# The residual moved into the shared expert's rows, and the closing layer norm divided among three engines

### What is the reference?

```python
def layer_norm(x, g, b):
    mu = jnp.mean(x, axis=-1, keepdims=True)
    var = jnp.mean(jnp.square(x - mu), axis=-1, keepdims=True)
    return (x - mu) * lax.rsqrt(var + 1e-5) * g + b

def moe_ffn(h, ...):
    ...
    routed = routed_experts(t, idx, wts, w_gate, w_up, w_down)   # 8 of 64 experts a token
    shared = swiglu(t, w_sh_gate, w_sh_up, w_sh_down)
    return (routed + shared).reshape(shp)

def decoder_layer(x, ...):
    ...
    x = layer_norm(DEEPNORM_ALPHA * x + mix, ln1_g, ln1_b)       # x1 in the kernel
    ffn = moe_ffn(x, ...)
    x = layer_norm(DEEPNORM_ALPHA * x + ffn, ln2_g, ln2_b)       # the last stage
```

### What does the change do?

The shared expert's rows are no longer copied out of PSUM by ScalarE and VectorE, a half each: VectorE writes both halves as `ALPHA * x1 + y` for the 16 full tiles, with x1 loaded into `x_own`. The routed experts' results are added to that in DRAM as before. The phase `combine` is gone; its work stands at the end of the block of `experts`. There, VectorE takes a tile's statistics, reciprocal and coefficients and multiplies by `ln_g`, ScalarE does the square root and the scaling and shift, GpSimd adds `ln_b`, and three buffers hold the sums. The last, short tile gets its residual there. Seven semaphores of the first phase are made earlier, and a range of semaphores is cleared at the start of the decode attention, where one more instruction stands on SyncE.

```diff
@@ decode_attention, SyncE
             sp.dma_start(table[:], ...).then_inc(table_in, 16)
+            sp.sem_clear(range(g.passed.num + 1, k_in[0].num))
             sp.wait_ge(zeroed, 3)
@@ experts, SyncE
+            def own_rows(n):
+                sp.dma_start(x_own[:], g.x1[ds(n * P, P), :]).then_inc(own_in, 16)
+            own_rows(0)
             next_gu(0, 0)
             store(0)
+            own_rows(1)
             with sp.Fori(1, SH - 1) as n:
                 store(n)
+                own_rows(n + 1)
+            sp.dma_start(ln_g[:], g.ln2_g[0].partition_broadcast(P)).then_inc(ln_in, 16)
+            sp.dma_start(ln_b[:], g.ln2_b[0].partition_broadcast(P)).then_inc(ln_in, 16)
...
+            def sum_rows(t):
+                wait(sp, finished, t - 2)
+                for half in range(2):
+                    sp.dma_start(acc[t % 3][0:rows_of(t), half * 512:(half + 1) * 512],
+                                 g.y[half][t * P:t * P + rows_of(t), :]).then_inc(sum_in[t % 3], 16)
+            sp.wait_ge(all_added, 1)
+            for t in range(3):
+                sum_rows(t)
+            for t in range(TT):
+                sp.wait_ge(finished, t + 1)
+                sp.dma_start(g.y_prompt[t * P:(t + 1) * P, :] if t < QT else g.y_sample,
+                             fin[t % 2][0:rows_of(t), :]).then_inc(out_stored[t % 2], 16)
+                if t + 3 < TT:
+                    sum_rows(t + 3)
@@ experts, GpSimd, after the last scatter has landed
+            pool.sem_inc(all_added, 1)
+            pool.wait_ge(ln_in, 32)
+            for t in range(TT):
+                pool.wait_ge(scaled, t + 1)
+                wait(pool, out_stored[t % 2], 16 * (t // 2))
+                n = rows_of(t)
+                nc.gpsimd.tensor_tensor(fin[t % 2][0:n, :], acc[t % 3][0:n, :], ln_b[0:n, :], ALU.add
+                                        ).then_inc(finished, 1)
@@ experts, ScalarE
-                if m is None:
-                    wait(act, y_out, n * 32)
-                    nc.scalar.copy(y[0][:], y_ps[0][:]).then_inc(y_act, 1)
...
+            for t in range(TT + 1):
+                if t < TT:
+                    n, u = rows_of(t), t % 3
+                    act.wait_ge(moments, t + 1)
+                    nc.scalar.activation(rs[0:n, u, 0:1], mv[0:n, u, 1:2], ACT.Sqrt, bias=eps[0:n, :]).then_inc(root, 1)
+                if t:
+                    n, u = rows_of(t - 1), (t - 1) % 3
+                    act.wait_ge(coef, t)
+                    nc.scalar.activation(acc[u][0:n, :], acc[u][0:n, :], ACT.Identity, bias=rs[0:n, u, 2:3],
+                                         scale=rs[0:n, u, 1:2]).then_inc(normed, 1)
@@ experts, VectorE
             def keep_y(n, m):
                 if m is None:
-                    wait(dve, y_out, n * 32)
-                    nc.vector.tensor_copy(y[1][:], y_ps[1][:]).then_inc(y_dve, 1)
+                    held(dve, own_in, n * 16 + 16, g.passed)
+                    for half, kept in ((0, y_act), (1, y_dve)):
+                        dve.wait_ge(downed, n * 2 + (half + 1))
+                        if half == 0:
+                            wait(dve, y_out, n * 32)
+                        nc.vector.scalar_tensor_tensor(
+                            out=y[half][:], in0=x_own[:, half * 512:(half + 1) * 512], scalar=ALPHA, in1=y_ps[half][:],
+                            op0=ALU.mult, op1=ALU.add).then_inc(kept, 1)
...
+            def statistics(t):
+                n, u = rows_of(t), t % 3
+                dve.wait_ge(sum_in[u], 32 * (t // 3 + 1))
...
+                for half in range(2):
+                    ins = nc.vector.bn_stats(st[0:n, u, half * 6:(half + 1) * 6],
+                                             acc[u][0:n, half * 512:(half + 1) * 512])
+                ins.then_inc(stats_done, 1)
+                dve.wait_ge(stats_done, t + 1)
+                nc.vector.bn_aggr(mv[0:n, u, :], st[0:n, u, :]).then_inc(moments, 1)
+
+            def coefficients(t):
+                n, u = rows_of(t), t % 3
+                dve.wait_ge(root, t + 1)
+                nc.vector.reciprocal(rs[0:n, u, 1:2], rs[0:n, u, 0:1]).then_inc(inverse, 1)
+                dve.wait_ge(inverse, t + 1)
+                nc.vector.scalar_tensor_tensor(out=rs[0:n, u, 2:3], in0=mv[0:n, u, 0:1], scalar=-1.0,
+                                               in1=rs[0:n, u, 1:2], op0=ALU.mult, op1=ALU.mult).then_inc(coef, 1)
+
+            def scale_rows(t):
+                n, u = rows_of(t), t % 3
+                dve.wait_ge(normed, t + 1)
+                nc.vector.tensor_tensor(acc[u][0:n, :], acc[u][0:n, :], ln_g[0:n, :], ALU.mult).then_inc(scaled, 1)
+            for t in range(TT + 2):
+                if t < TT:
+                    statistics(t)
+                if 1 <= t <= TT:
+                    coefficients(t - 1)
+                if t >= 2:
+                    scale_rows(t - 2)
-def combine(nc, g):
...
```

More of the change, by code:

```diff
@@ L119, in in_projection @@
         bank = [ctx.enter_context(nc.psum_tensor(f"p1_bank{b}", [P, 512], F32)) for b in range(8)]
+        last_out, conv_out, stored0, stored1, rows_out0, rows_out1, parts_out = sems(
+            nc, ctx, "last_out", "conv_out", "feat_stored0", "feat_stored1", "rows_out0", "rows_out1", "parts_out")
         (small_in, state_turned, state_kept, zeroed, x_zeroed, xt_ready, xt_act, xt_dve, w_in0, w_in1,
-         acc_ready, feat_ready, glu_ready, last_turned, last_kept, last_out, conv_step, conv_out, stored0,
-         stored1, rows_ps, rows_ready, rows_out0, rows_out1, tail_out, high_ready, low_ready, parts_out) = sems(
+         acc_ready, feat_ready, glu_ready, last_turned, last_kept, conv_step, rows_ps, rows_ready, tail_out, high_ready,
+         low_ready) = sems(
             nc, ctx, "small_in", "state_turned", "state_kept", "units_zeroed", "x_zeroed",
             "xt_ready", "xt_act", "xt_dve", "w_in0", "w_in1", "acc_ready", "feat_ready", "glu_ready", "last_turned",
-            "last_kept", "last_out", "conv_step", "conv_out", "feat_stored0", "feat_stored1", "rows_ps",
-            "rows_ready", "rows_out0", "rows_out1", "tail_out", "high_ready", "low_ready", "parts_out")
+            "last_kept", "conv_step", "rows_ps", "rows_ready", "tail_out", "high_ready", "low_ready")
         w_arrived = (w_in0, w_in1)
@@ L1473, in experts @@
         y = [sb(f"y_rows{half}", [P, 512]) for half in range(2)]
+        x_own = sb("x_own_rows", [P, D])
+        ln_g, ln_b = sb("ln2_g", [P, D]), sb("ln2_b", [P, D])
+        acc, fin = [sb(f"y_sum{u}", [P, D]) for u in range(3)], [sb(f"y_tile{u}", [P, D]) for u in range(2)]
+        st, mv, rs = sb("l2_stats", [P, 3, 12]), sb("l2_meanvar", [P, 3, 2]), sb("l2_rstd", [P, 3, 3])
+        eps = sb("eps2", [P, 1])
+        own_in, ln_in, eps_ready, all_added, tail_added, stats_done, moments, root, inverse, coef, normed, scaled, finished = sems(
+            nc, ctx, "x_own_in", "ln2_in", "eps2_ready", "all_added", "tail_added", "stats_done", "moments", "l2_root",
+            "l2_inverse", "l2_coef", "l2_normed", "l2_scaled", "l2_finished")
+        sum_in = sems(nc, ctx, *[f"y_sum_in{u}" for u in range(3)])
+        out_stored = sems(nc, ctx, *[f"y_out_stored{u}" for u in range(2)])
+        rows_of = lambda t: P if t < QT else TAIL
         bank = lambda n: ctx.enter_context(nc.psum_tensor(n, [P, 512], F32))
@@ L1570, in _ @@
             pair(E // 2 - 1, 0)
+            def sum_rows(t):
[12 more added lines that the diff above has]
+                    sum_rows(t + 3)
+            sp.wait_ge(out_stored[0], 16 * (TT // 2 + 1))
+            sp.wait_ge(out_stored[1], 16 * (TT // 2))
         @block.gpsimd
@@ L1698, in keep_y @@
                 act.wait_ge(downed, n * 2 + 1)
-                if m is None:
-                    wait(act, y_out, n * 32)
-                    nc.scalar.copy(y[0][:], y_ps[0][:]).then_inc(y_act, 1)
[L1702 to L1706, removed]
+                act.wait_ge(y_out, 32 * (SH - 1))
+                held(act, y_added[0], m * 16, g.passed)
+                nc.scalar.activation(y[0][:], y_ps[0][:], ACT.Copy,
+                                     scale=index[:].bitcast(F32)[:, ds(n, 1), 1]).then_inc(y_act, 1)
             def begin(e, u, i, first, last):
@@ L1718, in body @@
                 turned(n + 1)
-                if not isinstance(n, int) or n:
+                if m is not None:
                     keep_y(n - 1, m)
@@ L1727, in _ @@
             keep_y(last + (SH - 1), last)
+            act.wait_ge(eps_ready, 1)
+            for t in range(TT + 1):
[8 more added lines that the diff above has]
+                                         scale=rs[0:n, u, 1:2]).then_inc(normed, 1)
         @block.vector
@@ L1748, in keep_y @@
             def keep_y(n, m):
-                dve.wait_ge(downed, n * 2 + 2)
                 if m is None:
-                    wait(dve, y_out, n * 32)
-                    nc.vector.tensor_copy(y[1][:], y_ps[1][:]).then_inc(y_dve, 1)
```

(23 more changed lines are left out.)

### What does the profiler show before the change?

How to read it: one execution, slowest core, us unless ns; L and a number is a source line. 1 busy time by engine, 2 the same in 40 slices (tenths; PEclk the granted TensorE clock), 3 DMA queues, 4 the chain that set the end, 5 groups by cost and what they waited for, 6 DMA issues and landing times. The chain is left out here.

```text
span 4406.8 us, 68669 instructions
## 1 busy us (share of the span) xinstructions
PE 3781.5 (86%) x20727; PEld 2487.4 (56%) x20729; DVE 2218.8 (50%) x4209; ACT 1567.3 (36%) x3225; POOL 1214.7 (28%) x1019
## 2 busy tenths in 40 slices
PE   7999995888699888868882879999999999999960
PEld 4444444666566665534441656667666676677640
DVE  1701995777555554446655234444444443434538
ACT  1011113666445444333331224433434333433420
POOL 0012200000133333300002754444444444444430
PEclk9999997999899998978886999999999999999985
DMA  3013426330399999932214249987888876877956
GB/s 109 17 48 121 154 64 164 77 78 11 124 407 397 389 406 373 372 116 64 65 54 131 91 132 256 282 247 185 224 214 244 246 190 157 239 169 189 269 131 215
DMA packets 362775, 817.67 MB, mean 186 GB/s; under 512 B 32488, under 2 KB 212072, under 8 KB 327270
## 3 DMA queue, kind: packets, MB, share of 16 engines
q0 software_dynamic: 121760, 487.71, 36.3%
q1 hardware_dynamic: 240846, 327.71, 23.5%
HBM read 659.59 MB, written 156.10 MB: 185 GB/s over the span
## 5 line engine op out<-in xcount | busy, mean ns | idle before, releaser
L1588 POOL DMA_INDIRECT y_s<-y_rows,scatter_now x322 | 543.9, 1689 | 419.2 <-DVE scatter_now L1757 231.9
L1647 PE MATMUL y_ps<-down_w,hiddenT 128*128 (+1 forms) x1416 | 638.5, 594 | 1.3 <-DVE y_rows L1758 1.3
L1656 PE MATMUL gate_up_ps<-gu_high,x_highT 128*128 128x512 f32 x1416 | 574.1, 405 | 31.0 <-DVE x_lowT L1739 23.2
L198 PE MATMUL p_bank<-xT,wcol 128*128 128x512 f32 (+1 forms) x1600 | 592.9, 531 | 2.5 <-ACT rows L300 1.1
L1658 PE MATMUL gate_up_ps<-gu_high,x_lowT 128*128 128x512 f32 x1416 | 557.6, 394 | 0.0
L1657 PE MATMUL gate_up_ps<-gu_low,x_highT 128*128 128x512 f32 x1416 | 556.5, 393 | 0.0
L198 PEld LDWEIGHTS p_bank<-xT,wcol 128*128 128x128 f32 x1600 | 279.1, 191 | 299.3 <-issue 296.8
L1647 PEld LDWEIGHTS y_ps<-down_w,hiddenT 128*128 128x128 f32 x1416 | 255.5, 190 | 257.0 <-issue 256.4
L1745 DVE TENSOR_TENSOR gu_low<-gu_raw,gu_high 128x1024 fp32r<-128x1024 f32 x260 | 301.1, 1221 | 111.3 <-ACT gu_high L1695 107.5
L1580 POOL DMA_INDIRECT x_rows<-x_s,gather_now x179 | 179.8, 1004 | 582.9 <-DVE gather_now L1733 515.8
L1767 DVE TENSOR_TENSOR hidden<-silu_gate,gate_up_ps 128x256 f32<-128x256 f32 x177 | 74.2, 419 | 517.0 <-ACT silu_gate L1717 517.0
(11 more groups left out here) (268 smaller groups left out, 5394.5 us busy)
## 6 DMA issues: line engine op xcount, KB each, us to landing
gu_raw<-in_w_gate_dram SPq DMA_DIRECT2D x64, 1024.0 KB, 12.1
gu_raw<-in_w_up_dram SPq DMA_DIRECT2D x64, 1024.0 KB, 15.9
down_w<-in_w_down_dram SPq DMA_DIRECT2D x64, 1024.0 KB, 7.0
wcol<-in_w_in_dram SPq DMA_DIRECT2D x20, 512.0 KB, 3.9
x_s<-x SPq DMA_DIRECT2D x17, 512.0 KB, 2.8
out_dram<-rows POOLq DMA_DIRECT2D x8, 1024.0 KB, 7.7
x_res<-in_x_prompt_dram SPq DMA_DIRECT2D x16, 512.0 KB, 3.5
y_s<-y_rows SPq DMA_DIRECT2D x32, 256.0 KB, 2.0
```

The lines of the kernel that those rows point to most:

```text
L198: mm = nc.tensor.matmul(bank[c][:, 0:n], wcol[u][:, k, :], xT[:, k, s:s + n], start=(k == 0), stop=(k == KT - 1))
L1588: pool.indirect_dma_start(out=g.y[half], out_offset=bass.IndirectOffsetOnAxis(ap=to[half][:], axis=0), in_=y[half][:], in_offset=None, com ...
L1647: mm = nc.tensor.matmul(y_ps[half][:], hT[:, k, :], down[:, w(half, k)], start=(k == 0), stop=(k == F // P - 1))
L1656: nc.tensor.matmul(out, x_high[:, k, :], both(gu_high, k), start=(k == 0), stop=False)
```

### What were the times without the change?

| | |
|---|---|
| median of 3 runs | 4392.95 us |
| the profiled execution: span | 4406.8 us |
| busy: TensorE, VectorE, ScalarE, GpSimd | 3781.5, 2218.8, 1567.3, 1214.7 us |
| last scattering DMA of the experts starts | 4269.18 us |
| first issue of the last phase (SyncE) | 4278.55 us |
| first and last large VectorE operation of the last phase start | 4287.09 and 4402.22 us |
| window 4310 to 4407: VectorE busy, DMA share, moved | 83.70 of 97 us, 0.62, 212 GB/s |

### What was expected?

With no load running ahead, each last-stage turn was taken as a full round of 10.6 to 11 us; a start near 4280, thirteen rounds of 10.8 and the end gave 45 us more: from a 4393 median, 4437 us, range 4408 to 4462.

### What happened to the run time?

Slower: a run takes 0.8% more time than it did.

The changed kernel takes 4431.06 us (median of 5 runs, 4421.79 to 4443.81), the kernel before 4399.3 us beside it: a ratio of 1.008, with a 95% interval of 1.0054 to 1.0106. It is slower by 32 us.

What follows compares the result with a forecast made beforehand.

Steps and rivals of the forecast that it cites:

- The round trip: Last stage: statistics, product, GpSimd's addition, store and next load run in series each turn, 10.6 to 11 us against 6.9.
- Merge and coefficients: Last stage, VectorE after the statistics: about 0.45 us for the merge and about 0.45 for the coefficients in each round.
- The store and load together: Last stage, 1 MB store and load: 0.93 us from store's issue to load's, 4.1 to land, 5.0 together.
- The sooner start: Start of the last stage: dropping the barrier between two blocks starts it some 7 us sooner, near 4280.
- The end: After thirteen rounds to 4436: last tiles, GpSimd's last additions and the store lead to about 4452.
- The residual in the shared expert's blocks: Shared expert's blocks: VectorE keeps both halves and one load is added; VectorE idles there, so nothing is counted.
- The way to be wrong: Last stage: loads about 2.5 us, GpSimd adds in 1.2, round near 8, about 4400; faster 0.06, within 0.5% 0.14.

### Why was the prediction right, and where its terms were off?

**The main cause.** The change made the closing layer norm a chain in which no load runs ahead. VectorE multiplies a tile two turns after taking its statistics, and only three buffers exist, so each load waits until the tile three ahead of it is wholly done, and the next statistics wait for that load. In the changed kernel VectorE stood waiting for a load in 14 turns, 96.8 us in all; a tile took 9.8 us, against 6.78 before. With nothing changed but six buffers in place of three, the kernel took 4338.14 us, 1.1% less than the kernel before, where three take 4431.06, 0.8% more. With four buffers it took 4358.85, with five 4344.59. With three buffers kept, but each tile multiplied one turn sooner, it took 4389.09, no different from the kernel before.

**The round trip, forecast at 10.6 to 11 us.** The forecast was that a tile's statistics, product, addition on GpSimd, store and the load that follows stand in series in every turn. It was this step that carried it, and it held in kind. In one turn of the trace it reads: 1.67 us from the statistics to the product, 1.30 to GpSimd's start, 2.36 for its addition and the hand-over to SyncE, and 4.34 from the store's issue to the load's landing, 9.67 in all. Thirteen turns, from 4296.25 to 4423.53, averaged 9.79. Two terms had been set too high. Merge and coefficients were put at 0.9 us behind the statistics and took 0.4, since the square root of the tile before is long done. The store and load together were put at 5.0 us: 0.93 from the store's issue to the load's and 4.1 for the load to land, as in the kernel before. In the changed kernel the load's issue came 0.39 us behind the store's and the load landed 3.8 to 4.5 us after that, so that together they took 4.1 to 4.9. Why the kernel before had 0.93 there no run shows. These two made 13 x (10.8 - 9.79) = 13 us of the 14 by which the forecast of +45 us exceeded the 31.0 that the stretch from the last scatter to the end really grew.

**How near the number came.** 4437 us was forecast and 4431.06 measured, but some of that is luck: the forecast added 44 us to a median of 4392.95, and the change added 32 us to a median of 4399.3.

**The sooner start, forecast at 7 us from the barrier alone.** From the last scatter to the first operation of the stage it was 17.9 us before and 8.3 after, 9.6 us saved. Of that, 4.6 us is the first issue coming sooner after the last scatter, where the barrier is gone; 1.35 is that no issues for the scales, the shifts and x1 stand ahead of the sums; and 3.6 is that the first sums reach VectorE 3.56 us after their issue in place of 7.19, with fewer transfers ahead of them. The rest of that stretch took 160.3 us instead of 119.7. What was lost there less what was saved at the start, 40.6 - 9.6, is the 31.0. The end was forecast at 16 us behind the last round and took 18.4.

**The residual in the shared expert's blocks, forecast as costless.** Nearly so. With the residual move alone, these blocks took 194.5 us against 192.2, and the stretch from the last scatter to the end 19.5 us less; the kernel took 4383.59 us, 0.2% below the kernel before, with an interval that reaches 1.0. So this part of the change did no harm and shortened the last stage; in the changed kernel that gain was spent inside the round trip.

**The way to be wrong** named a load of 2.5 us and an addition on GpSimd as fast as VectorE's. The load landed 3.8 to 4.5 us after its issue, and the addition took 2.34 us against VectorE's 1.22. Even with the addition given to VectorE, the three-buffer kernel took 4414.7 us, slower than before. That way was not open.

**What the forecast did not see** is that a VectorE operation with two tensor inputs does not run beside GpSimd's addition. For most of the stage it did not matter in this order, since GpSimd adds while VectorE waits for a load; for the last, short tile, when no load is left to wait for, it held VectorE up twice, by 2.2 and 2.1 us. But it decides what the division among engines is worth once loads run ahead. With six buffers VectorE's product (1.21 us) and GpSimd's addition (2.34 us) shut each other out and make a turn of 3.57 us; with VectorE doing both a turn takes 4.06. The kernel with all of it on VectorE took 4336.34 us, no different from 4338.14.

### What carries over to other kernels?

When a loop is rewritten as a software pipeline, count the buffers against it: the turn in which a buffer's next load is needed, minus the turn at whose end the buffer is let go, is the number of turns that share one round trip. With three buffers it was one here, and every turn paid the whole trip, however light each engine's part; with four it was two, and the turn was half as long. Divide work among engines only after that; first ask what the waits would be with deeper buffers. An addition on GpSimd that takes 2.34 us where VectorE needs 1.22 brought no gain that the whole time showed, because the two also exclude each other.

### What did the runs show of the hardware?

- A VectorE operation with two tensor inputs in SBUF did not run beside a GpSimd addition that reads SBUF, even as small as 128x1: with the product moved one turn sooner that operation took 2.33 us, the length of the addition, against 0.16 alone. In the changed kernel's last turns a 64x1024 product that began 0.09 us behind an addition took 3.32 us, against 1.21 for the full tile's alone.
- It goes the other way too: with six buffers and the residual back in the last stage, where VectorE's 1.21 us residual operation had started 0.16 us before it, GpSimd's addition was recorded at 3.26 us in place of 2.34.
- The form of the operand decides. The same 128x1 value computed with the second operand as a scalar took 0.21 us beside a running addition, and a 128x1024 product with one factor in PSUM took 1.21 us beside it, as fast as from SBUF alone.
- Once the waits were gone, the DMA engines had a share of 0.97 at 328 GB/s, with 0.5 MB read and 0.5 MB written for each tile, and VectorE waited for three of the loads in 37 us. With 1 MB read and 0.5 MB written for each tile they had 0.98 at 346 GB/s.
